# Both output projections of a two-layer hybrid backbone recast as seven products a group

## What was changed

Both output projections go over to seven products a group. A general `downs(stage, ...)` takes the place of `down` and of `gemm_and_norm`, for the four stages `out0`, `dn0`, `out1`, `dn1`. In the output projections the chunks are paired within each half of the mixer's channels: chunk c with c + 4 in chunks 0 to 7 (the first block) and the same in 8 to 15 (the second). So a block still holds the chunks that it held, and the first group can still begin before the second half is merged. Each block has four pairs and so 28 products (7 x 4). In the first group these come in another order: the two products of raw weights and raw tokens first, then those that need sums.

VectorE makes the operand sums at the end of each mixer, in `out_sums` (the weight sums of block 0, four token sums over all four pairs of the first half) and `out_begun` (the weight sums of block 1, the token sums of the second half pair by pair). In layer 0 `out_sums` stands ahead of the merging of the GLA heads; in layer 1 it stands behind all merging. The sums go to parts of the arena that are free by then (`OUT_SUMS`, `OUT_SIDES`). `residual` is gone; `down_taken` adds up the products of all four stages.

The diff also rewrites bookkeeping (names of stages in place of layer numbers, counts in `DOWN_AT`, `PAIRED_AT`, `SIDES_AT`), and it prepares `conv_stage` for seven products, which no stage uses (`SEVENS` has only `up0` and `up1`). The core of it:

```diff
-DOWN_PAIRS = (4, 4, HALF_FC - 8)
+DOWN_PAIRS = {"out0": (4, 4), "dn0": (4, 4, HALF_FC - 8), "out1": (4, 4), "dn1": (4, 4, HALF_FC - 8)}
...
+        OUT_SUMS = [[area(arena, at, 4, 4 * P) for at in ats] for ats in ((16384, 8192), (4096, 6144))]
...
-            def gemm_and_norm(stage, src, total, tag, meanwhile=None):
-
-                for g in range(D // CB):
-                    gemm(stage, g, src, total, lo=NORMS[tag][2] * CTX, meanwhile=meanwhile if g == 0 else None)
-                norm_total(tag)
...
+                    if g == 0 and stage.startswith("out"):
+                        def side_ready(n):
+                            if part == 0:
+                                pe.wait_ge(U["sides"], SIDES_AT[stage] + n)
+                            else:
+                                pe.wait_ge(W["paired"], PAIRED_AT[stage] + 4)
+
+                        product(b0, 0, True, raw_weights(0, 0), lambda q: tokens(q, 0, 0))
+                        product(b3, b3_at // CTX, True, raw_weights(1, 0), lambda q: tokens(q, 1, 0))
+                        pe.wait_ge(W["sums"], DOWN_AT[stage] + k + 1)
+                        product(b2, 0, True, summed(4), lambda q: tokens(q, 1, 1))
+                        side_ready(1)
+                        product(b1, 1, True, summed(1), side(0))
+                        side_ready(2)
+                        product(b0, 1, False, summed(2), side(1)).then_inc(W["products"], 1)
+                        side_ready(3)
+                        product(b1, 0, False, summed(3), lambda q: tokens(q, 0, 1)).then_inc(W["products"], 1)
+                        side_ready(4)
+                        product(b2, 1, False, raw_weights(1, 1), side(2)).then_inc(W["products"], 2)
...
+                    if k == 0 and meanwhile:
+                        meanwhile()
...
-            gemm_and_norm("out0", lambda c: mixT[:, c, :], 16, "ffn0", gla_transposes)
+            downs("out0", "ffn0", gla_transposes)
...
                 own(copy(stat[:, 30:31], stat[:, 30:31]).then_inc(S["summed"], 1), S["summed"])
+                out_sums(0)
                 dve.wait_ge(S["mix_rs"], 2)
...
-            def residual(stage, i, which):
...
+            def out_sums(i):
+
+                mixed_ = (mixT, mixT1)[i]
+                down_added_weights(f"out{i}", 0)
+                dve.wait_ge(S["mixed"], (8, 20)[i])
+                halves_ = mixed_[:, 0:KC, :].rearrange("p (m c) (s u l) -> p m u c s l", m=2, u=2, l=P)
+                b11, b12, b21, b22 = (halves_[:, m, u] for m in range(2) for u in range(2))
+                t1, t2, t4 = (OUT_SIDES[i][0][n][:, :, 0:(2 - i) * P].rearrange("p c (s l) -> p c s l", l=P) for n in range(3))
+                for n, (o, x, y) in enumerate(((t1, b12, b11), (t2, b22, t1), (b12, b22, b12), (t4, b21, t2))):
+                    tt(o, x, y, ALU.subtract).then_inc(U["sides"], 1)
+                    dve.wait_ge(U["sides"], SIDES_AT[f"out{i}"] + n + 1)
+
+            def out_begun(i):
+
+                stage = f"out{i}"
+                if i == 1:
+                    out_sums(1)
+                down_added_weights(stage, 1)
+                for q in range(4, 8):
+                    dve.wait_ge(S["mixed"], (8 + q + 1, 16 + (8 + q % 4 + 4) // 2 + 1)[i])
+                    pair_sums(stage, q)
+                downs(stage, 2)
...
-            residual("out1", 1, 0)
+            out_begun(1)
```

More of the change, by code:

```diff
@@ new lines, in raw_halves, with down_part, down_block @@
+        def raw_halves(tile):
+            return [raw[:, tile, :, PAD + P * u:PAD + P * (u + 1)] for u in range(2)]
+        def down_part(stage, k):
+            return divmod(k, len(DOWN_PAIRS[stage]))
+        def down_block(stage, k):
+            n, part = plan.down[stage][k], down_part(stage, k)[1]
+            pairs = DOWN_PAIRS[stage][part]
+            a = ring[:, (n - FIRST) % RING, 0:2 * pairs * CB].rearrange("p (k c m n) -> p k c m n", k=2, c=pairs, m=2)
+            return n, pairs, sum(DOWN_PAIRS[stage][:part]), a
@@ L1048, in conv_stage, with turned @@
                 info = CONVS[stage]
-                for g in range(info["tiles"] // 2):
-                    src = lambda c, s=span(stage, 2 * g): hT[:, c, s]
-                    if g > 0:
-                        gemm(stage, g, src, KC, lo=span(stage, 2 * g).start)
-                    elif stage == "xbc":
-                        gemm_after(stage, src, 0, "mix0")
+                first, end = SEVENS.get(stage, (info["tiles"] // 2,) * 2)
+                def turned(g):
                     for t in (2 * g - 2, 2 * g - 1):
@@ L1412, in down, with side @@
[L1412 to L1416 removed]
+                    def side(n):
+                        return lambda q: down_side(stage, n, q)
@@ L1419, in down, with sevens @@
                     keep_clock(4)
-            def up(i):
+            def sevens(stage, after=None):
+                first, end = SEVENS[stage]
+                i = LATENTS_ONLY[stage]
+                spread, far_bank, near_bank = SEVEN_HOMES[stage][0], *SEVEN_BANKS[stage][1:]
                 def product(bank, weights, tokens, start=True):
@@ L1481, in up @@
-                p1(PLAIN[i])
-                p2(PLAIN[i])
-                for j in range(PLAIN[i], FC):
+                    pe.wait_ge(U["adds"], ADD["up_far", stage, j])
+                    product(far_bank, raw_weights(j, 1, 1), side(3), start=False).then_inc(U["products"], 1)
+                p1(first)
+                p2(first)
+                for j in range(first, end):
                     p6(j)
                     p7(j)
-                    if j > PLAIN[i]:
+                    if j > first:
```

475 lines of the change are left out of this document (282 added, 193 removed).

## The program it belongs to

```python
def swiglu(h, w1, w3, w2):
    return (jax.nn.silu(h @ w1) * (h @ w3)) @ w2

# even_mixer, merge(): y from the SSD heads, o from the GLA heads, each (tokens, 1024)
    return jnp.concatenate([y, o], axis=-1) @ w_out          # 2048 -> 1024
# odd_mixer, merge(): 16 heads of 128
    return o.reshape(b, t, GDN_VAL) @ w_out                  # 2048 -> 1024
# reference(), per layer
    yc, yl = even_mixer(...)  # or odd_mixer(...)
    x = x + g1 * yl                                          # context likewise in layer 0
    x = x + g2 * swiglu(rms_norm(x, norm_ffn[i]) * (1.0 + sc2) + sh2, w1, w3, w2)
```

## Baseline

| | us |
|---|---|
| runs | 1936.46, 1936.03, 1929.91 |
| median | 1936.03 |
| profiled execution, its own time | 1933.88 |
| its span, first to last instruction | 1932.1 |
| TensorE busy in it | 1866.8 (97%) |
| VectorE busy in it | 996.4 (52%) |
| mean granted TensorE clock | 0.989 of full |

### Its profile

The page is one execution under the profiler, slowest core; times in us unless marked ns, Lnnn a source line. Parts: engine busy times, 40 slices in busy tenths (PEclk is TensorE's granted clock), DMA queues, the critical chain, the costliest instruction groups (busy, mean ns, idle before and its releaser), DMA issues.

```text
span 1932.1 us, 32187 instructions
## 1 busy us (share of the span) xinstructions
PE 1866.8 (97%) x13268; PEld 1326.2 (69%) x13268; DVE 996.4 (52%) x2022; ACT 580.8 (30%) x1340; POOL 125.0 (6%) x122
## 2 busy tenths in 40 slices
PE   6999999999999999999999999999989998999997
PEld 2444677776664448888888874445765666889997
DVE  2551576202782033345543365556857878056865
ACT  4121223622552021111100041224355777122210
POOL 0000231000000000000000000000211111000000
PEclk9999999998999999999999999999989999999999
DMA  7433101132401212222222231212225201344442
GB/s 296 174 128 136 72 22 44 66 141 111 162 6 44 85 70 76 88 89 88 87 97 82 69 121 72 68 64 88 89 82 184 89 2 67 111 151 160 169 162 101
DMA packets 28016, 193.71 MB, mean 100 GB/s; under 512 B 3004, under 2 KB 4285, under 8 KB 5854
## 3 DMA queue, kind: packets, MB, share of 16 engines
q1 hardware_dynamic: 27826, 191.51, 27.4%
q10 hardware_dynamic: 44, 0.14, 0.0%
HBM read 190.59 MB, written 1.05 MB: 99 GB/s over the span
## 4 chain that ended last, share of the span: by engine, by line
PE 88%; DVE 6%; ACT 3%; issue 1%; DMA 1%; POOL 0%; SPq 0%; ACTq 0%; DVEq 0%; POOLq 0%
PE psum L815 87%; DVE ws_sb L2325 2%; DVE gl_tmp_sb L2325 1%; ACT ws_sb L1778 1%; ACT arena_sb L1778 1%; DMA arena_sb<-w 1%; DVE ws_sb L2328 1%; ACT wide_sb L1778 1%; PE psum L1079 0%; DVE xT_sb L2328 0%; POOL wide_sb L2966 0%; PE psum L1015 0%; PE psum L1228 0%; ACT const_sb L1778 0%; PE psum L1239 0%
## 5 line engine op out<-in xcount | busy, mean ns | idle before, releaser
L815 PE MATMUL psum<-hT_sb,ring_sb 128*128 128x512 f32 (+3 forms) x1600 | 487.6, 456 | 1.1 <-ACT hT_sb L1778 1.1
L815 PEld LDWEIGHTS psum<-hT_sb,ring_sb 128*128 128x128 f32 (+1 forms) x1600 | 277.3, 189 | 194.3 <-issue 178.4
L1778 ACT ACTIVATE ws_sb<-psum 128x256 f32<-128x256 f32 (+5 forms) x373 | 164.6, 443 | 774.8 <-PE psum L815 764.4
L815 PE MATMUL psum<-arena_sb,ws_sb 128*128 128x256 f32 (+3 forms) x2064 | 345.0, 319 | 1.7 <-DVE hT_sb L2325 0.9
L815 PEld LDWEIGHTS psum<-arena_sb,ws_sb 128*128 128x128 f32 (+1 forms) x2064 | 289.6, 182 | 36.8 <-issue 12.4
L815 PE MATMUL psum<-arena_sb,ring_sb 128*128 128x256 f32 (+2 forms) x1200 | 291.2, 396 | 2.9 <-ACT arena_sb L1778 1.7
L815 PEld LDWEIGHTS psum<-arena_sb,ring_sb 128*128 128x128 f32 x1200 | 203.8, 191 | 81.6 <-issue 60.3
L815 PE MATMUL psum<-ring_sb,hT_sb 128*128 128x256 f32 (+3 forms) x1248 | 240.6, 372 | 0.1
L815 PEld LDWEIGHTS psum<-ring_sb,hT_sb 128*128 128x128 f32 (+1 forms) x1248 | 194.0, 176 | 53.0 <-issue 21.5
L2325 DVE TENSOR_TENSOR ws_sb<-ws_sb,psum 128x256 f32<-128x256 f32 (+2 forms) x218 | 87.6, 408 | 120.9 <-ACT ws_sb L1778 65.8
L2325 DVE TENSOR_TENSOR ws_sb<-ring_sb 128x512 f32<-128x512 f32 x132 | 92.9, 704 | 77.0 <-PE psum L815 72.9
(11 more groups left out here) (197 smaller groups left out, 1920.6 us busy)
## 6 DMA issues: line engine op xcount, KB each, us to landing
ring_sb<-w SPq DMA_DIRECT2D x146, 1024.0 KB, 4.8
hT_sb<-w SPq DMA_DIRECT2D x16, 1024.0 KB, 5.1
arena_sb<-w SPq DMA_DIRECT2D x8, 1024.0 KB, 18.9
ring_sb<-w SPq DMA_DIRECT2D x8, 768.0 KB, 4.1
xT_sb<-x SPq DMA_DIRECT2D x1, 2048.0 KB, 9.8
const_sb<-consts SPq DMA_DIRECT2D x1, 2048.0 KB, 9.4
y<-xT_sb SPq DMA_DIRECT2D x1, 1024.0 KB, 4.8
ring_sb<-w SPq DMA_DIRECT2D x2, 256.0 KB, 3.9
```

The costliest lines, as they stand in the source:

```text
L815: return nc.tensor.matmul(o, l, r, start=start, stop=stop, **kw)
L1778: return nc.scalar.activation(o, i, func, **kw)
```

## A guess before measuring

TensorE, busy for 97% of the span, was taken to bound the kernel. Gains of 10.9 us in out0 and 3.0 in out1 make 13.9 off 1933.88 (1920.0) or the median 1936.03 (1922.1): 1921 us, range 1917 to 1925.

## Measured

Faster: a run takes 0.87% less time than it did.

The changed kernel took 1917.05 us (median of four executions, 1914.65 to 1918.8), the kernel before 1934.22 beside it (1929.91 to 1936.46): 17.2 us less by the medians. The ratio is 0.9913 with a 95% interval of 0.9891 to 0.9935, that is 16.8 us less (12.6 to 21.1). The forecast was 1921, a gain of 14 to 15. The profiled execution of the changed kernel took 1917.34, with a span of 1915.5.

What follows compares the result with a forecast made beforehand.

Steps and rivals of the forecast that it cites:

- The pace: Both output projections: a product of four pairs takes 1.725 us with 256 columns and 0.895 with 128.
- the rival of weight loads that aren't hidden: In out1, 182 ns weight loads set the pass time: 31 us more, 1952 us; chance 0.03.
- Start of out0: First block unbroken in 12.08 us, merging ends at 600.6, turning at 602.9, then a TensorE stall of 2.2 us.
- The stall: In out0's block 1, TensorE waits 2.2 us for VectorE's pair sums after three products.
- the cover: Early out0: VectorE's slack for new sums, 3.8 us before, used up; rival that it breaks: 1928 us, chance 0.09.
- End of out0: Last squares of out0 stand at 692.1 against 702.97: 10.9 us less.
- out1: First block gains nothing, a 1.4 us stall for pair sums follows, squares at 1701.2 against 1704.20: 3.0 us less.
- The clock rival: Waits in the first blocks keep the clock low: +6 us for one, +12 for both, 1927 to 1933; chance 0.08.
- Its 2 us for the median's place: Whole kernel: 2 us allowed for where a median falls among runs that spread over 6.5 us.
- The sum: Both output projections: 10.9 + 3.0 = 13.9 us less, giving 1920.0 or 1922.1; 1921 was said.
- Two readings: Layer 1's down projection: whole blocks each 6.3 us without a wait; out1: VectorE about 8 us a group, TensorE 12.5.

Runs made afterwards that it cites:

- more: Changed kernel with the last of out0's four token sums made three times, 2.5 us more VectorE work ahead of the merging; 1923.2 us (one execution), out0 111.60.
- again: The kernel before, run again without an edit; 1934.43 us (median of 11), ratio 1.0005.
- only0: Changed kernel with out1 put back to the form of before, so only out0 is new; 1919.52 us (four executions), ratio 0.9934 to the kernel before.
- only1: Changed kernel with out0 put back to the form of before, so only out1 is new; 1931.54 us (ten executions), ratio 0.9992 to the kernel before.
- after_again: The changed kernel, run again without an edit; 1918.81 us (five executions), ratio 0.9928 to the kernel before.

## Afterwards

### Why the prediction was right, point by point

**The pace.** Four products each of `out0` and `out1` in the changed kernel, from start to start:

```profile
615.83 7.07 PE L876 MATMUL psum<-arena_sb 128*128 128x256 f32 x32
...
622.74 5.34 PE L876 MATMUL psum<-arena_sb,ring_sb 128*128 128x256 f32 x24
...
1648.87 3.74 PE L876 MATMUL psum<-arena_sb 128*128 128x128 f32 x32
...
1652.44 2.84 PE L876 MATMUL psum<-arena_sb,ring_sb 128*128 128x128 f32 x24
```

That is 1.73 us each for 1.725, and 0.89 for 0.895. A pass of 128 columns keeps its 0.112 us with both operands in the arena, so the rival of weight loads that aren't hidden has nothing for it. No group after the first waited for sums.

**Start of out0.** Block 12.19 us (said 12.08), merging ended 16.5 behind the first product (16.6), block 1 began 19.0 behind it (18.9). The stall was 1.9 in place of 2.2, since TensorE was free 24.3 us behind its first product (24.1 counted) and the last pair sum was there at 26.1 (26.3). That the cover is used up here was argued from rows; more shows it.

**End of out0.** 108.08 us to the last squares; the walk gave 692.1 - 584.03 = 108.07.

**out1.** 57.48 in place of 57.35; waits of 0.6 and 1.2 where 1.4 was said for the second. Two errors nearly cancel here: TensorE had its pair sums 14.1 us behind the first product (14.5 counted), and the squares came 3.05 behind the start of the last product (2.66 counted, from a product of three pairs). And the base was mis-sized: the profile of before held a first block whose 32 products took 7.77 us, in again and only0 7.17 and 7.23. Like for like the new form gives 59.3 - 57.0 = 2.3 us, not 3.0. The prediction saw the low clock there and took it as fixed.

**The clock rival.** The clock cost `out1` 0.7 us at most (only1), not 6: TensorE works through the first block, and the clock comes back in it. In the changed kernel's profile it came back just as `out1` began (0.50 from 1624 to 1630, then 0.93 and 1.00), which is luck: in only1 it was low under both raw products. What the prediction didn't weigh is that the clock falls in some executions in stretches far from the change, which moves the median of three or four executions by some us. Its 2 us for the median's place cover most of that: by the medians 17.2 in the first four executions and 13.6 in the next five, 13.2 by the stages.

**The sum.** 13.9 forecast, 13.9 (11.4 to 16.4) measured with the second set by the ratio, 13.2 by the stages. That two of these agree to the tenth is chance; that all lie within a us is the mechanism. The 17.2 of the first set isn't the mechanism's: its median, 1917.05, stands at the very foot of the 1917 to 1925 that was said, some 3 us of it by the clock.

**Two readings.** The earlier trace rows show two products of the down projection, not whole blocks without a wait; that is in the earlier trace rows, where TensorE is busy 68.00 of 68 us. And 12.5 us of TensorE times 40.53 / 68 is 7.5 us of VectorE a group, not 8. Neither enters the sum.

### What to carry to other kernels

Time a change by its stages, from the same event to the same event in both traces; `out0` repeated to 0.01 us here, and `out1` to 0.1 where the clock came back alike, while whole executions spread over 8. Where each execution has its mean clock on record, compare those of like clock. Where sums are made on an in-order engine between two users, make them wide, all pairs in one operation per kind, and let the consumer wait for each kind: four operations of 1.25 us in place of sixteen of 0.43 took a stall away that no cheaper product could. Work put into an engine's waits takes as long as its neighbours let it: price it by rows of that stretch, not of a quiet one.

### What the runs showed of the hardware

The granted clock falls in the middle of the kernel in some executions and not in others: in the profiles here at 465 (10 us, about 3.5 us lost), 576 (about 1.7) and 1572 (10 us in again, about 4 lost). Ahead of these places TensorE was not full: 1.23 and 1.02 us busy of 2 from 460 to 464 in before, 1.42 and 1.45 from 572 to 576 in after_again, 0.60 and 1.45 from 1568 to 1572 in again. But the same work comes out both ways: again had 1.28 and 1.02 from 460 to 464, and there the clock stayed up, as it did in the changed kernel with 1.64 and 0.85. What tips it was not found out. Not every fall costs time: five of the ten profiles, only0 among them, have one of a few us that begins between 1332 and 1348, and with it only0's stretch between the projections is the shortest of all, 941.28. The Trainium skill, TensorE: Matmul & The Clock Gate, Part 1, says that the moment at which the clock comes up at a kernel's start varies from run to run; the traces here show that falls in its middle vary too.

VectorE's sum of 128x512 took 0.69 us alone and up to 1.64 beside a GpSimd operation of 1.59. The Trainium skill, SBUF — State Buffer, Terms, says that the two share a pair of ports which one of them holds for a whole instruction; the row of 1.64 agrees with that but for 0.1 us: it ended 0.55 us behind the end of the GpSimd operation, where its whole 0.69 would follow.
